# Bank rotation of the second tile's transposes, and one split's place, at the block ends of a two-block transformer kernel

## What was changed

The second tile's turns get six PSUM banks in place of four. TensorE makes six transposes, then the second tile's first chunk, then the last two transposes, then the other three chunks. At ends 2 and 3 the last half of the first tile's fourth chunk (three matmuls, one row of pairs) is kept back and put between the six transposes and the second tile's first chunk. ScalarE makes the split of chunk `h0 + 3` ahead of its normalization of the first tile; VectorE's order stays.

```diff
-        TURN_B = [[[0, 1, 6, 7], [0, 1, 2, 3]], [[0, 1, 6, 7], [0, 1, 2, 3]], [[0, 1, 4, 5], [0, 1, 2, 3]],
-                  [[0, 1, 6, 7], [0, 1, 2, 3]]]
+        TURN_B = [[[0, 1, 6, 7], [0, 1, 2, 3, 6, 7]], [[0, 1, 6, 7], [0, 1, 2, 3, 6, 7]],
+                  [[0, 1, 4, 5], [0, 1, 2, 3, 4, 5]], [[0, 1, 6, 7], [0, 1, 2, 3, 6, 7]]]
...
# ScalarE and VectorE, turned
-                    src = ps[banks[k % 4]][:, 0:P]
+                    src = ps[banks[k % len(banks)]][:, 0:P]
...
# ScalarE, boundary
                 scale_squares(b, 0)
+                split(h0 + 3)
                 normed(b, 0)
-                split(h0 + 3)
...
# TensorE, turned
+                nb = len(TURN_B[b][i])
...
-                    if k >= 4 and b == 0:
-                        e.wait_ge(s_tfd if k % 2 else s_tfa, 4 * i + (k - 4) // 2 + 1)
-                    elif k >= 4:
-                        e.wait_ge(s_tTl, t_n(b, i, k - 4))
-                    e.transpose(ps[TURN_B[b][i][k % 4]][:, 0:P], xn[:, i, k * P:(k + 1) * P], ident).then_inc(s_tp, 1)
+                    if k >= nb and b == 0:
+                        e.wait_ge(s_tfd if k % 2 else s_tfa, 4 * i + (k - nb) // 2 + 1)
+                    elif k >= nb:
+                        e.wait_ge(s_tTl, t_n(b, i, k - nb))
+                    e.transpose(ps[TURN_B[b][i][k % nb]][:, 0:P], xn[:, i, k * P:(k + 1) * P], ident).then_inc(s_tp, 1)
...
# TensorE, boundary
-                n_w = N_AHEAD[b]
-                for i in range(2):
-                    if i:
-                        turned(b, 1, 0, KT)
-                    for c in range(4):
-                        e.wait_ge(s_tTl, t_n(b, i, 2 * c + 1))
-                        m = tstat(h0 + c, [[AHEAD_B[b][i]]], [[xt(2 * c + j, 0, i)] for j in range(2)], n_w, c == 0,
-                                  c == 3)
-                        if i:
-                            m.then_inc(s_used, 1)
-                    if i == 0:
-                        m.then_inc(s_ahead, 1)
+                def ahead(i, c, only=None):
+                    e.wait_ge(s_tTl, t_n(b, i, 2 * c + 1))
+                    return tstat(h0 + c, [[AHEAD_B[b][i]]], [[xt(2 * c + j, 0, i)] for j in range(2)], N_AHEAD[b], c == 0,
+                                 c == 3, only)
+
+                for c in range(3):
+                    ahead(0, c)
+                if b < 2:
+                    ahead(0, 3).then_inc(s_ahead, 1)
+                    turned(b, 1, 0, 6)
+                else:
+                    ahead(0, 3, 0)
+                    turned(b, 1, 0, 6)
+                    ahead(0, 3, 1).then_inc(s_ahead, 1)
+                ahead(1, 0).then_inc(s_used, 1)
+                turned(b, 1, 6, KT)
+                for c in range(1, 4):
+                    ahead(1, c).then_inc(s_used, 1)
```

## The program it belongs to

```python
# first block
x = x + gt1 * _rmsnorm(mix_x, g_post_mix)              # end 0: mix_x = [pool, attention] @ w_out
y = _sq_relu_mlp(_modulate(x, g_pre_mlp, sh2, sc2), w_mlp_in, w_mlp_out)
x = x + gt2 * _rmsnorm(y, g_post_mlp)                  # end 1
# second block
x = x + 0.5 * swiglu(rmsnorm(x, ffn1_norm), ffn1_w_gate, ffn1_w_up, ffn1_w_down)   # end 2
proj = rmsnorm(x, mix_norm) @ w_in
...
x = x + concatenate([out_a, out_b]) @ w_out            # end 3
x = x + 0.5 * swiglu(rmsnorm(x, ffn2_norm), ffn2_w_gate, ffn2_w_up, ffn2_w_down)
x = rmsnorm(x, final_norm)
```

## Baseline

| | before |
|---|---|
| time, median of 3 runs | 840.62 us |
| the profiled execution's own time | 839.39 us |
| its span in the profile | 837.5 us |
| TensorE (PE) matmul busy | 811.5 us, 97% |
| VectorE (DVE) busy | 557.4 us, 67% |
| ScalarE (ACT) busy | 467.1 us, 56% |
| the 64 transposes of L1733 | median 273 ns each |
| granted TensorE clock, mean | 0.995 of full |

### Its profile

One profiled execution on the slowest core, in us unless ns is written; L12 is line 12 of the kernel. 1 busy time (PEld: TensorE's weight loads), 2 busy tenths in 40 slices (PEclk: granted clock), 3 DMA queues, 4 the chain that ended last, 5 costly groups with the idle time before them and its releaser, 6 DMA issues.

```text
span 837.5 us, 12123 instructions
## 1 busy us (share of the span) xinstructions
PE 811.5 (97%) x4442; PEld 666.7 (80%) x4442; DVE 557.4 (67%) x975; ACT 467.1 (56%) x883; POOL 44.8 (5%) x55
## 2 busy tenths in 40 slices
PE   4999999899999999999999999999999999999996
PEld 1898757788888888788888888887677888888885
DVE  2389675768887766667666665596676576666653
ACT  4572576556445553665555554575776565555541
POOL 1000000100000000100000000059000000000000
PEclk9999999999999999999999999999999999999999
DMA  9997872339877666078667655285123386666501
GB/s 358 408 387 276 330 273 76 101 102 349 297 260 236 216 198 178 25 220 268 206 197 216 200 164 166 73 319 154 50 78 127 104 278 216 195 212 202 175 1 51
DMA packets 45243, 166.27 MB, mean 199 GB/s; under 512 B 4993, under 2 KB 5121, under 8 KB 44929
## 3 DMA queue, kind: packets, MB, share of 16 engines
q1 hardware_dynamic: 44896, 164.98, 58.8%
q10 hardware_dynamic: 288, 0.52, 0.2%
HBM read 164.43 MB, written 1.05 MB: 198 GB/s over the span
## 4 chain that ended last, share of the span: by engine, by line
PE 76%; issue 1%; ACT 1%; DVE 1%; POOLq 0%; POOL 0%; ACTq 0%; DVEq 0%
PE ps L1457 24%; PE ps L1459 12%; PE ps L1484 12%; PE ps L1486 11%; PE ps L1488 11%; PE ps L1659 1%; PE ps L1733 1%; PE ps L1703 1%; PE ps L1684 1%; PE ps L1896 0%; PE ps L1661 0%; PE ps L1477 0%; PE ps L1479 0%; PE ps L1478 0%; DVE lo L959 0%
## 5 line engine op out<-in xcount | busy, mean ns | idle before, releaser
L959 DVE TENSOR_TENSOR lo<-raw,hi 128x1024 fp32r<-128x1024 f32 (+2 forms) x247 | 293.9, 1218 | 105.2 <-ACT hi L508 105.1
L1457 PE MATMUL ps<-T,hi 128*128 128x512 f32 x864 | 303.6, 392 | 0.0
L508 ACT ACTIVATE hi<-raw 128x1024 fp32r<-128x1024 f32 (+2 forms) x247 | 249.5, 1044 | 16.0 <-DMA raw<-in_w_in_v 7.0
L1459 PE MATMUL ps<-T,lo 128*128 128x256 f32 x864 | 243.5, 282 | 0.0
L1457 PEld LDWEIGHTS ps<-T,hi 128*128 128x128 f32 x864 | 162.2, 188 | 35.2
L1484 PE MATMUL ps<-hi,T 128*128 128x512 f32 (+2 forms) x504 | 170.2, 396 | 0.7 <-DVE T L1207 0.7
L1486 PE MATMUL ps<-lo,T 128*128 128x512 f32 (+2 forms) x504 | 167.4, 390 | 0.0
L1488 PE MATMUL ps<-hi,T 128*128 128x512 f32 (+2 forms) x504 | 167.4, 390 | 0.0
L1459 PEld LDWEIGHTS ps<-T,lo 128*128 128x128 f32 x864 | 163.1, 189 | 2.4
L1488 PEld LDWEIGHTS ps<-hi,T 128*128 128x128 f32 x504 | 94.9, 188 | 20.0
L1486 PEld LDWEIGHTS ps<-lo,T 128*128 128x128 f32 x504 | 95.0, 189 | 19.7
(11 more groups left out here) (209 smaller groups left out, 755.7 us busy)
## 6 DMA issues: line engine op xcount, KB each, us to landing
raw<-in_ffn_down SPq DMA_DIRECT2D x44, 512.0 KB, 3.6
raw<-in_ffn_gate SPq DMA_DIRECT2D x40, 512.0 KB, 4.3
raw<-in_ffn_up SPq DMA_DIRECT2D x40, 512.0 KB, 4.2
raw<-in_w_mlp_out SPq DMA_DIRECT2D x32, 512.0 KB, 4.5
raw<-in_w_mlp_in SPq DMA_DIRECT2D x28, 512.0 KB, 4.3
raw<-in_w_mod_p SPq DMA_DIRECT2D x24, 512.0 KB, 6.5
raw<-in_w_mod_c SPq DMA_DIRECT2D x16, 512.0 KB, 6.1
raw<-in_w_out SPq DMA_DIRECT2D x16, 512.0 KB, 5.1
```

The costliest lines, as they stand in the source:

```text
L508: e.activation(HI[SLOT[h]][:, 0:w], raw[n % RAW][:, 0:w], ACT.Copy).then_inc(s_hi, 1)
L959: e.tensor_tensor(LO[SLOT[h]][:, 0:w], raw[n % RAW][:, 0:w], HI[SLOT[h]][:, 0:w], ALU.subtract).then_inc(s_lo, 1)
L1457: e.matmul(o, a[:, k * P:(k + 1) * P], X[:, k].rearrange("p s w -> p (s w)"), start=(k == 0), stop=(k == KT - 1), skip_group_check=True)
L1459: m = e.matmul(o[:, 0:L], b[:, k * P:(k + 1) * P], Xh[:, k, :], start=False, stop=(k == KT - 1), skip_group_check=True)
```

## Forecast, written ahead of the run

TensorE was taken to bound the kernel, 97% busy. Savings of 1.0 + 0.9 + 0.4 - 0.2 + 0.35 + 0.35 + 0.4 = 3.2 us off 840.6 gave 837.4 us, range 836.3 to 839.8.

## Timing with the edit

Change in run time: -0.31%.

The changed kernel takes 837.31 us (median of 20 runs, 834.72 to 841.26), the kernel before, run beside it, 840.57 us (20 runs, 837.82 to 841.25). The ratio of the times is 0.9969, 95% interval 0.9959 to 0.998: 0.3% faster, 3.26 us by the medians. The profiled execution has a span of 834.6 us (837.5 before); busy times are all but the same (PE 810.6 us, DVE 557.3, ACT 467.1), so nothing was removed and only waiting went.

The account below looks back on a forecast made before the run.

Parts of the forecast that it names:

- What is given back at an end reaches the end of the kernel: At block ends: time a boundary gives back there should reach the kernel's end; 3.2 us in all.
- TensorE has whole gaps only at block ends: Whole kernel: TensorE is 97% busy, with whole idle gaps only where a block ends.
- The second tile's turns at the last two ends: Third and fourth ends: six transposes and the kept row fill the wait, saving 0.9 and 1.0 us.
- The new turns at the first two ends: First and second ends, without kept row: 0.4 us saved at the second, 0.2 us added at the first.
- The sooner split: First tile's turns: 0.35 us back at each of the last two ends, about 0.4 at the first, nothing at the second.
- The way to slower: All four ends: one longer wait drops the clock, three more slow stretches cost 4.2 us, 841.6 or 842.5; slower: 0.04.
- A transpose had been put down at 0.11 us: Second tile's turns: unhindered transposes take about 0.11 us each, four taking 0.60 us with their pipeline tail.

Follow-up runs that it names:

- the changed kernel once more: The changed kernel with nothing altered, run again beside the kernel before: median 836.46 us, ratio 0.9964 to the kernel before.
- eight transposes first: Against the changed kernel, six banks kept, all eight second-tile transposes ahead of the kept row and first chunk: median 837.00 us, ratio 0.9965 to the kernel before.

## Looking back

### Why the prediction was right, and where one of its steps missed

The main cause of the measured 3.26 us: at the ends TensorE, which bounds the kernel, had stood still until ScalarE and VectorE had read the second tile's transposes out of PSUM, and now does work in that time that it had to do anyway: at the fourth end the second tile's first chunk starts 1.38 us after its first transpose and not 2.0 us. The parts, by the time from the first tile's first transpose to the matmul behind the second tile's last chunk, add up to the 3.18 us that the ends lost: 1.05 us for ScalarE's sooner split (measured with the split moved alone), 2.13 us for the second tile's turns.

- **What is given back at an end reaches the end of the kernel.** Right. The stretches between the ends are the same within 0.06 us before and after, and the ends together fell from 65.3 to 62.1 us. That TensorE has whole gaps only at block ends was too broad: it also waits 12.5 us for weights at the start (11.5 in the changed kernel's trace) and three times, for 0.3 to 0.9 us, between the third and the fourth end, where the changed kernel waits as long.
- **The second tile's turns at the last two ends: six transposes and the kept row cover the wait for VectorE's first two passes, 1.0 and 0.9 us less.** Right: with the split already in place the rest of the change took 1.07 us off the fourth end (15.51 to 14.44) and 0.94 off the third (13.42 to 12.48). The first chunk started 1.38 us after the first transpose at the fourth end, where 1.3 and a handoff of 0.1 had been put down. With the kept row taken out the two ends grew by 0.69 and 0.57 us and the chunk still started after 1.38 us. With four banks and the same order the last three ends grew by only 0.2 us each: what counts is how much of TensorE's work lies under the wait, more than how many banks there are.
- **The new turns at the first two ends, which have no kept row: 0.4 less at the second, 0.2 more at the first.** Right: 0.35 less and 0.23 more (19.37 us with the split alone, 19.60 with the whole change). The first end's chunk waits for pairs that go through an extra pass, starts 2.0 us after the first transpose either way, and the old order had hidden all eight transposes in that time.
- **The sooner split, which frees the first tile's turns from a late low half: 0.35 at each of the last two ends, 0.4 at the first, none at the second.** Here a step missed. At the third end the split brought nothing: with it alone that end took 13.42 us, as before. The 0.35 was read at the fourth end and carried over. The chunks of the third end are 832 wide, not 1024, and VectorE had its low half done well before the transposes, as the kernel before shows at its third end:

```profile
526.04 1.03 DVE L959 TENSOR_TENSOR lo<-raw,hi 128x832 fp32r<-128x832 f32 x1 [1.06 <-ACT hi L508]
...
528.75 0.60 PE L1733 MATMUL ps<-cols,arena 128*128 128x128 f32 x4
...
530.58 0.60 PE L1733 MATMUL ps<-cols,arena 128*128 128x128 f32 x4
```

The low half ended at 527.07, 1.7 us ahead of the first transpose, and the second four ran in 0.60 us already. The same wait (1.06 us) stood ahead of it and cost nothing. The miss was made up at the other two ends that the split touches: 0.49 us at the fourth, 0.56 at the first, where 0.41 came at the first tile's turns and 0.15 through the chain to the second's. So 1.05 us stands where 1.1 had been put down, from two ends and not three: that this part of the sum still came out is luck, two sizes too small beside one too large. At the second end none was right, yet not because nothing moved: the first tile's chunk started 0.13 us sooner (2.18 us after the first transpose, 2.31 before), and TensorE then stood 0.17 us for the second tile's normalized rows, where it had not waited.
- **The way to slower: after the new order's longer wait the clock falls to half at all four ends, 1.4 us for each further one.** It did not come. (With the 1.1 us of the split lost as well this way leads to 842.7 us, not the 842.5 put down.) Over 340 to 360, 520 to 545 and 630 to 665 us the granted clock was 1.00 in every trace; over 166 to 176 us it was 0.83 in the traces before and after. The Trainium skill ("TensorE: Matmul & The Clock Gate", Part 1, What's actually happening) says that the number of slow matmuls at the start of one and the same kernel differs from run to run. The traces show such a difference in the middle of the kernel, at the first end: the kernel without the kept row, whose first end has the changed kernel's instructions, had 0.66 over that stretch and lost 1.27 us to it, near the 1.4 put down for one. That is over a third of the whole gain, between two traces of the same instructions there.

A transpose had been put down at 0.11 us behind another. In the changed kernel six in a row took 0.82 us at full clock, 0.11 us from start to start, and each lasts 273 ns (median of the kernel before). The Trainium skill ("TensorE: Matmul & The Clock Gate", Part 4: PE-mode transpose) names about 275 ns for a 128x128 transpose in bf16 within one kernel; the 273 ns measured here in float32 lie beside it.

### What to carry to other kernels

Where TensorE fills PSUM for other engines and then needs what they make of it, look at the first result that it needs, not at the last buffer that they free. The order "as many transposes as there are banks, then independent matmuls, then the first dependent chunk, then the rest" was worth 0.9 to 1.1 us an end here; without independent matmuls 0.35 us, and where the chunk waited longer than all transposes take it cost 0.2. At an end without independent matmuls it is better to make all transposes first, with the six banks: that order was 0.21 and 0.16 us shorter at the first two ends. Using each order where it is the better one was not tried. And a gap seen at one site is to be read at each site before it is multiplied: a wait of 1.06 us cost nothing where one of 1.22 us cost 0.49.

### What the runs showed of the hardware

An execution's time moved by 2.7 us with the mean granted clock of TensorE (the kernel before: median 838.0 us of six runs at 0.999, 840.7 us of eleven at 0.994), while stretches at the full clock repeated within 0.02 to 0.06 us between traces.

Before the last microseconds of the traces the clock stood at half in two places. One is the first end, in all eight: TensorE had stood 1.26 us and again 1.13 us (0.31 and 0.44 before), and matmuls of 512 columns then came every 0.43 us in place of 0.23. The other is the start of the program, in three of the eight (the kernel before, the changed kernel once more, eight transposes first), where TensorE waits for weights. The kernel before, then the changed kernel's first trace (stretch: us, busy us of the engines with counts, granted clock, DMA share, GB/s):

```profile
8.00:40.00 32.00, 27.31 (x255) 18.92 (x256) 11.70 (x28) 16.62 (x32) 1.55 (x2) 0.95 1.03 409
```

```profile
8.00:40.00 32.00, 28.26 (x253) 19.04 (x254) 11.45 (x28) 16.27 (x32) 1.41 (x2) 1.00 1.03 409
```

At the first end, the granted clock over 166 to 176 us was 0.83 in all three traces with the eight transposes ahead of the first chunk; in the five with transposes left behind it, 0.83 in three and 0.66 in two. Whether that order makes the lower one likelier is open. The medians before and after lie 2.75 and 2.59 us above their own lowest times, which speaks against a large effect. But 3 of the changed kernel's 30 runs had a mean clock of 0.998 or more, against 16 of 50 of the kernel before, and by the means of the first 20 runs each the gain is 2.8 us, where the ends give 3.2; the scatter of the runs can explain that difference too.
